# Interleaving the high and low weight products of the expert hidden blocks on TensorE

**Profile.** One profiled execution on the slowest core, in us unless ns is written; L12 is line 12 of the kernel. 1 busy time (PEld: TensorE's weight loads), 2 busy tenths in 40 slices (PEclk: granted clock), 3 DMA queues, 4 the chain that ended last, 5 costly groups with the idle time before them and its releaser, 6 DMA issues.

```text
span 2694.6 us, 44253 instructions
## 1 busy us (share of the span) xinstructions
PE 2539.2 (94%) x14322; PEld 2226.3 (83%) x14322; DVE 1967.6 (73%) x3572; ACT 1288.6 (48%) x1914; POOL 746.8 (28%) x754
## 2 busy tenths in 40 slices
PE   7889997899899999999999999889998999999998
PEld 5679875898789888888888888679887888888887
DVE  5768756687557998567777777567998567777776
ACT  4656556565444155444444444554155544444443
POOL 0300003000000200245555555230100245555554
PEclk9999999999899999999999999989999999999999
DMA  5136541356555422666666665424523666666664
GB/s 192 55 118 185 182 146 55 124 182 190 161 165 172 133 79 77 196 204 190 190 188 192 190 191 181 141 77 146 154 63 100 207 187 193 191 190 187 192 190 146
DMA packets 169935, 424.64 MB, mean 158 GB/s; under 512 B 13373, under 2 KB 65981, under 8 KB 169070
## 3 DMA queue, kind: packets, MB, share of 16 engines
q1 hardware_dynamic: 166832, 418.86, 50.4%
q10 hardware_dynamic: 3006, 4.49, 0.5%
HBM read 420.11 MB, written 3.18 MB: 157 GB/s over the span
## 4 chain that ended last, share of the span: by engine, by line
PE 85%; DVE 8%; ACT 3%; issue 2%; POOL 1%; DVEq 1%; DMA 0%; ACTq 0%; SPq 0%; POOLq 0%
PE PS L456 18%; PE PS L457 18%; PE PS L458 17%; PE PS L689 13%; PE PS L771 8%; PE PS L691 7%; PE PS L799 2%; DVE oh L1969 2%; DVE lo L1383 1%; DVE oh L1966 1%; PE PS L638 1%; PE PS L746 1%; ACT arena L999 1%; DVE arena L1527 1%; PE PS L618 0%
## 5 line engine op out<-in xcount | busy, mean ns | idle before, releaser
L1383 DVE TENSOR_TENSOR lo<-raw,hi 128x1024 fp32r<-128x1024 f32 x716 | 1062.4, 1508 | 521.0 <-ACT hi L928 519.2
L928 ACT ACTIVATE hi<-raw 128x1024 fp32r<-128x1024 f32 x716 | 747.0, 1052 | 330.5 <-PE PS L458 305.8
L456 PE MATMUL PS<-hi,Ah 128*128 128x512 f32 x1024 | 402.7, 393 | 12.5 <-DVE lo L1383 7.1
L457 PE MATMUL PS<-lo,Ah 128*128 128x512 f32 x1024 | 402.1, 393 | 0.0
L458 PE MATMUL PS<-hi,Al 128*128 128x512 f32 x1024 | 399.5, 390 | 0.0
L689 PE MATMUL PS<-xx,hi 128*128 128x512 f32 x1504 | 371.4, 389 | 0.0
L456 PE MATMUL PS<-xx,hi 128*128 128x256 f32 x1152 | 330.2, 287 | 2.5 <-DVE xx L1431 2.5
L689 PEld LDWEIGHTS PS<-xx,hi 128*128 128x128 f32 x1504 | 282.3, 188 | 58.6
L457 PE MATMUL PS<-xx,hi 128*128 128x256 f32 x1152 | 329.0, 286 | 0.0
L458 PE MATMUL PS<-xx,lo 128*128 128x256 f32 x1152 | 328.9, 285 | 0.0
L1304 ACT ACTIVATE gl<-gl 128x256 f32<-128x256 f32 x188 | 78.5, 417 | 479.8 <-DVE gl L2012 479.8
(11 more groups left out here) (226 smaller groups left out, 3560.5 us busy)
## 6 DMA issues: line engine op xcount, KB each, us to landing
raw<-in_peer_u SPq DMA_DIRECT2D x256, 512.0 KB, 3.6
raw<-in_peer_v SPq DMA_DIRECT2D x256, 512.0 KB, 4.4
raw<-in_ffn_w_up SPq DMA_DIRECT2D x88, 512.0 KB, 3.6
raw<-in_ffn_w_down SPq DMA_DIRECT2D x44, 512.0 KB, 4.2
raw<-in_peer_w_q SPq DMA_DIRECT2D x32, 512.0 KB, 4.3
raw<-in_da_w_qkv SPq DMA_DIRECT2D x24, 512.0 KB, 4.5
raw<-in_conv_w_in SPq DMA_DIRECT2D x24, 512.0 KB, 3.6
raw<-in_attn_w_qkv SPq DMA_DIRECT2D x12, 512.0 KB, 4.4
```

Of the source, the lines that this page charges most:

```text
L456: pe.matmul(o, ah, bh, start=start, stop=False)
L457: pe.matmul(o, ah, bl, start=False, stop=False)
L928: cp.activation(hi[:, s, 0:size], raw[:, s, 0:size], ACT.Copy).then_inc(hi_made, 1)
L1383: V.tensor_tensor(lo[:, s, 0:size], raw[:, s, 0:size], hi[:, s, 0:size].bitcast(F32), ALU.subtract).then_inc(lo_made, 1)
```

**Starting point.**

- median of 3 runs: 2696.36 us (2693.3 to 2697.04)
- the profiled execution's own time: 2696.36 us
- its span: 2694.6 us
- TensorE matmul busy: 2539.2 us (94%)
- TensorE weight load busy: 2226.3 us (83%)
- VectorE busy: 1967.6 us (73%)
- ScalarE busy: 1288.6 us (48%)
- GpSimd busy: 746.8 us (28%)
- mean granted TensorE clock: 0.979
- share of the last chain on TensorE: 85%
- of it the 512-column matmuls of `hidden` (L689): 13%
- of it the 256-column matmuls of `hidden` (L691): 7%

**Computes.**

```python
def _peer(xn, w_q, subkeys, u_tab, v_tab):
    # ...
    def expert_block(args):
        xc, ic, gc = args
        u = jnp.take(u_tab, ic, axis=0)
        h = jnp.einsum("cd,ced->ce", xc, u)
        a = gc.astype(xc.dtype) * jax.nn.gelu(h, approximate=False)
        return jnp.einsum("ce,ced->cd", a, jnp.take(v_tab, ic, axis=0))
```

**Modification.** In `hidden` the eight 512-column matmuls and the eight 256-column matmuls no longer form two runs, one behind the other: for each of the eight pieces k the 256-column matmul with `lo` follows the 512-column one with `hi`. Number, shapes, operands and the waits are the same, and so is the instruction that signals `split_used`. Each element of the bank's first half gets the same sixteen products in another order. `Ah` and `Al`, the stationary side of `values`, are allocated behind `kept` instead of ahead of `con`, so that `con`, `pT`, `selT`, `gl` and `kept` lie 4096 bytes per partition lower and `Ah` and `Al` higher.

```diff
@@ -192,8 +192,6 @@
         xx = sb("xx", [P, 2, KD, T], F32R)
         xh, xl = xx[:, 0], xx[:, 1]
         xw = sb("xw", [P, KD, T], F32, offset=xl_at)
-        Ah = sb("Ah", [P, 2, T], F32R)
-        Al = sb("Al", [P, 2, T], F32R)
         early = sb("early", [P, RING, BLK], F32, offset=hi_at)
         con = sb("con", [P, C_ALL])
         pT = sb("pT", [P, N_COLS])
@@ -203,6 +201,8 @@
         gl = sb("gl", [P, 2, T])
         kept = sb("kept", [P, KEPT - IN_X - 16, T])
         Af = kept[:, 0:2, :]
+        Ah = sb("Ah", [P, 2, T], F32R)
+        Al = sb("Al", [P, 2, T], F32R)
         small = sb("small", [P, 256])
         actH = sb("actH", [P, FT, T], F32R, offset=arena_at)
         actL = sb("actL", [P, FT, T], F32R, offset=arena_at + FT * T * 4)
@@ -682,13 +682,13 @@
                     elif layer:
                         pe.wait_ge(h_summed, P - LEAD)
                     s = n % RING
-                    both = PS[:, 6 + i % 2, :].rearrange("p (c t) -> p c t", c=2)
                     for k in range(KD):
                         if i == LEAD and k % 2 == 0:
                             pe.wait_ge(S("x_low"), 4 * layer + k // 2 + 1)
-                        pe.matmul(both, hi[:, s, k * P:(k + 1) * P], xx[:, :, k, :], start=k == 0, stop=False)
-                    for k in range(KD):
-                        m = pe.matmul(both[:, 0, :], lo[:, s, k * P:(k + 1) * P], xh[:, k, :], start=False, stop=k == KD - 1)
+                        w = slice(k * P, (k + 1) * P)
+                        both = PS[:, 6 + i % 2, :].rearrange("p (c t) -> p c t", c=2)
+                        pe.matmul(both, hi[:, s, w], xx[:, :, k, :], start=k == 0, stop=False)
+                        m = pe.matmul(both[:, 0, :], lo[:, s, w], xh[:, k, :], start=False, stop=k == KD - 1)
                     m.then_inc(split_used, 1)
```

**Outcome.** Run time went up by 0.6%.

The kernel after takes 2710.75 us (2710.36 to 2716.01), against 2696.36 us before: 1.006 of it, with a 95% interval of 1.0049 to 1.0072. That is 14.4 us slower: well clear of the noise, though under 1%.

A forecast was written before the change was run, and what follows sets the result against it. The prediction took TensorE to bound the loop. Each pair of matmuls was to cost 0.226 + 0.119 us in either order and the moved buffers nothing, so the sum was 0 us and the forecast 2696 us, range 2688 to 2707 us.

The forecast's parts named there:

- TensorE bounds the loop: In the loop with `hidden` and `values`: the matmul side is busy all 350 us at clock 1.00, VectorE only 258.27 us.
- The two sizes cost 0.226 and 0.119 us in either order: In `hidden`: a 512-column and a 256-column matmul keep these times when alternated, so the change sums to 0 us.
- What the one step from 256 back to 512 columns costs: From `hidden` into `values`: first matmul 0.12 us behind its load's start, so a weight load just fits and the step adds nothing.
- The moved buffers change nothing: `Ah` and `Al` allocated elsewhere: no instruction on the chain changes, counted as nothing.
- The way in which it could end slower: In `hidden`: a load barely fitting under each short matmul leaves about 10 ns per pair, 15 us, 2711 us; slower had chance 0.23.

**Why the prediction was wrong.**

The prediction said no change, 2696 us, with a range up to 2707 us. The kernel took 2710.75 us. The main cause is that a matmul of 512 columns behind one of 256 columns takes up to 14 ns more from its start to the next start than in an undisturbed row, and the change makes TensorE go back from 256 to 512 columns eight times in each of 188 blocks instead of once. With the new order alone and the buffers left in place the kernel took 2714.26 us, 18 us more than before, 15.4 us of it in the two loops. With the same alternation of `hi` and `lo` but 512 columns in all matmuls, every distance from start to start was 226 or 227 ns. The move of `Ah` and `Al` costs too, 12 us by itself (2708.59 us), 9.3 us of it in the loops and the stages of `values` alone ahead of them. The two overlap: together they cost 17.9 us in these stages, and 14.4 us of the median time.

- **TensorE bounds the loop: right.** It stays busy through 350 of 350 us at a clock of 1.00 in both kernels, with 1777 matmuls before and 1756 after. No other engine's wait came into the chain, so every nanosecond of a matmul's distance reaches the end.
- **The two sizes cost 0.226 and 0.119 us in either order: wrong, the step that failed.** In the changed order the distances from a long matmul to the next start are 226, 232, 240, 236, 232, 240, 236, 232 ns, and those from a short one 114 to 120. The sixteen matmuls of one `hidden` take 2810 ns in place of 2766. With the old place of `Ah` and `Al` the disturbance also runs on into the next ten matmuls of `values`, 2784 ns in place of 2747.
- **What the one step from 256 back to 512 columns costs was read in the kernel before, as nothing: read too short.** The prediction looked at the first matmul of `values`, which starts 0.12 us behind the start of its load and of the last short matmul, and stopped there. The cost lies behind that: the next five distances are 233, 236, 228, 233 and 230 ns, 27 ns over five times 226.7 in sum, in each round of the kernel before. The page of the profile of the kernel before had a trace of it: a mean record of 393 ns for the first of each three matmuls of `values` (L456) beside 389 ns for the 512-column ones of `hidden` (L689), of the same size, in the two lines below. A step that costs something once cannot be counted as free when it is made eight times.

```profile
L456 PE MATMUL PS<-hi,Ah 128*128 128x512 f32 x1024 | 402.7, 393 | 12.5 <-DVE lo L1383 7.1
...
L689 PE MATMUL PS<-xx,hi 128*128 128x512 f32 x1504 | 371.4, 389 | 0.0
```

- **The moved buffers change nothing: wrong.** `Ah` and `Al` went 18048 bytes further, 128 bytes beside a multiple of 256, against `hi`, `lo` and `xx`. In the stage in which `values` runs alone, where the order is untouched, the distance rose from 226.7 to 232.4 ns on average (311 and 302 matmuls in 70 us). With the same move and 128 bytes of padding the time was back at 2696.86 us; with 128 bytes of padding and no move it was 2705.58 us; with every buffer 128 bytes further it was 2696.11 us.
- **The way in which it could end slower, a weight load that only just fits under the short matmul and so leaves a gap of about 10 ns per pair, 2711 us: the right time by luck, for the wrong reason.** There is no gap behind the short matmul, whose mean distance even fell from 119.1 to 116.7 ns; the long one's grew, from 226.7 to 234.7. The pair costs 5.6 ns more, 8.4 us over 1504 pairs, and the rest of the loss lies in `values`, by either part of the change.

The Trainium skill ("TensorE: Matmul & The Clock Gate", Step-by-step: what each phase is for) says that TensorE has two independent read ports and that loading the next weights takes no read bandwidth from the running matmul. Here the place of the weights is not free even so: with `Ah` and `Al` 128 bytes off, the same matmuls needed 232.4 ns instead of 226.7. That it is read bandwidth that they lose is not shown. The same page of the Trainium skill (Back-to-back issue gap) has about 216 ns for the isolated gap of a 512-column matmul and about 131 ns a matmul for a sustained row of load and matmul pairs; the undisturbed rows here, each matmul with its own load, have 226.7 ns, and the measurement decides.

Two things in the traces narrow down what `Ah` and `Al` must be in step with. Ahead of the loop TensorE reads nothing but `Ah` and `Al` as the stationary side and `hi` and `lo` as the moving one. And the load of the next stationary side starts 2 to 5 ns behind the start of the running matmul, so that it falls under it: in the loops of all four kernels with `Ah` and `Al` 128 bytes off, the last matmul of `values`, under which not `Ah` or `Al` but `hi` is loaded for the next `hidden`, is back at 226 or 227 ns. This points at the load of the one against the moving side of the other; no run moved `hi` or `lo` alone.

What stays open: why a change of size disturbs the matmuls behind it, and why 128 bytes do. With the buffers 128 bytes off the distances of `values` alone repeat every 21 matmuls (with the pad of 128 bytes and no move every 6 in the first layer, 233.3 ns on average, and every 21 in the second), although the program repeats every 12. So it is a rhythm and not a cost of single instructions; that it comes from how the two streams read is a guess.

**What to carry to other kernels.**

Where TensorE is busy all the time, keep matmuls of one size together, and look at the distances of the five or ten matmuls behind a change of size, not only at the first. When buffers of a matmul are moved, try to keep the stationary and the moving ones at the same offset within 256 bytes; here being 128 bytes off cost 8 to 9 us in the stages concerned, and 9 to 13 us of 2696 in the total times. Offsets other than 0 and 128 were not tried. A reordering and a move in one change are measured apart, since costs that disturb the same matmuls do not add up: here 15.4 and 9.3 us made 17.9.

**What the runs showed of the hardware that was not expected.**

- 512-column float32r matmuls follow each other after 226.7 ns in an undisturbed row, and after 232.4 ns on average, in a pattern of 228 to 241 ns that mostly has a period of 21, where the stationary buffer lies 128 bytes off against the moving ones modulo 256. Moves by 0, 1792, 10240 and 18176 bytes were fast; moves by 128, 9856 and 18048 bytes were slow.
- Eight 256-column matmuls in a row have a distance of 120 ns, the first 113. Behind them the 512-column ones need five (after a run of eight) to ten matmuls (after the alternation) to come back to 226.7 ns, and with the buffer 128 bytes off they don't come back until the last matmul ahead of the next `hidden`, whose buffers are in step.
